# Grouped attention on eight NeuronCores: score slots issued in pairs instead of one by one

**Profiler page.** One profiled execution on the slowest core, in us unless ns is written; L12 is line 12 of the kernel. 1 busy time (PEld: TensorE's weight loads), 2 busy tenths in 40 slices (PEclk: granted clock), 3 DMA queues, 4 the chain that ended last, 5 costly groups with the idle time before them and its releaser, 6 DMA issues.

```text
span 3903.5 us, 59874 instructions; the slowest of 8 cores (3868.8 to 3903.5 us)
## 1 busy us (share of the span) xinstructions
PE 3631.9 (93%) x21853; PEld 1872.1 (48%) x22269; DVE 1491.2 (38%) x2444; ACT 1465.2 (38%) x2047; POOL 440.6 (11%) x508
## 2 busy tenths in 40 slices
PE   1899999998689999999998999998999999999998
PEld 0345545454345555555543555554444444444443
DVE  2546332326223333323246333334333255533325
ACT  1314401017467776110144665555310152340013
POOL 2003000003012221000030000012000020200002
PEclk9789999999789999999999999999999999999999
DMA  9152353412000002443211111012343321121212
GB/s 207 29 82 33 50 92 55 71 22 60 12 6 5 3 17 50 71 86 60 41 22 42 32 26 26 23 28 39 60 87 66 59 44 33 33 39 33 44 33 87
DMA packets 42682, 186.10 MB, mean 48 GB/s; under 512 B 3872, under 2 KB 5152, under 8 KB 31776
## 3 DMA queue, kind: packets, MB, share of 16 engines
q0 software_dynamic: 28656, 149.43, 21.7%
q1 hardware_dynamic: 13744, 32.81, 2.6%
HBM read 323.27 MB, written 8.39 MB: 85 GB/s over the span
## 4 chain that ended last, share of the span: by engine, by line
PE 84%; ACT 5%; DVE 4%; issue 4%; DMA 2%; POOL 0%; DVEq 0%; ACTq 0%; SPq 0%; POOLq 0%; another core or an unknown queue 0%
PE PS L995 33%; PE PS L1007 15%; PE PS L965 9%; PE PS L1095 6%; PE PS L1075 3%; PE PS L976 3%; PE PS L1058 3%; PE PS L1065 3%; ACT PR L1293 2%; PE PS L1119 2%; DMA ADA<-ada 1%; PE PS L1197 1%; PE PS L1021 1%; DVE T L1384 1%; PE PS L1209 1%
## 5 line engine op out<-in xcount | busy, mean ns | idle before, releaser
L995 PE MATMUL PS<-H,W 128*128 128x512 bf16 (+1 forms) x6203 | 1296.6, 368 | 13.9 <-ACT H L1241 6.6
L995 PEld LDWEIGHTS PS<-H,W 128*128 128x128 bf16 x6336 | 618.1, 98 | 676.5 <-issue 13.3
L1265 ACT ACTIVATE S<-PS 128x512 f32<-128x512 f32 (+1 forms) x396 | 226.4, 572 | 1428.1 <-PE PS L995 1428.0
L1293 ACT ACTIVATE PR<-PS 128x1024 bf16<-128x1024 f32 (+1 forms) x584 | 590.0, 1016 | 319.6 <-PE PS L1075 206.1
L1355 DVE SCALAR_TENSOR_TENSOR XT<-PS,MOD,XT 128x512 f32<-128x512 f32 (+1 forms) x672 | 483.7, 723 | 560.0 <-PE PS L1007 286.4
L1007 PE MATMUL PS<-G,W 128*128 128x512 bf16 (+1 forms) x3098 | 657.3, 369 | 7.8 <-ACT H L1226 3.9
L1429 DVE TENSOR_TENSOR G<-S,PS 128x512 bf16<-128x512 f32 (+1 forms) x396 | 260.5, 658 | 1015.2 <-PE PS L995 973.5
L1007 PEld LDWEIGHTS PS<-G,W 128*128 128x128 bf16 x3168 | 308.4, 98 | 330.7 <-issue 6.1
L965 PE MATMUL PS<-H,W 128*128 128x512 bf16 (+1 forms) x1692 | 382.8, 387 | 8.8 <-ACT H L1241 6.1
L965 PEld LDWEIGHTS PS<-H,W 128*128 128x128 bf16 x1728 | 175.1, 102 | 208.9 <-issue 83.1
L1384 DVE TENSOR_TENSOR T<-XT,RS 128x512 f32<-128x512 f32 (+1 forms) x296 | 211.6, 744 | 71.1 <-ACT RS L1236 58.7
(11 more groups left out here) (122 smaller groups left out, 2633.7 us busy)
## 6 DMA issues: line engine op xcount, KB each, us to landing
W<-weights POOLq DMA_DIRECT2D x83, 1024.0 KB, 12.1
ADA<-ada POOLq DMA_DIRECT2D x96, 512.0 KB, 6.2
ROPE<-rope SPq DMA_DIRECT2D x28, 512.0 KB, 3.5
XT<-x SPq DMA_DIRECT2D x4, 2048.0 KB, 26.6
out<-XT SPq DMA_DIRECT2D x8, 1024.0 KB, 4.2
W<-weights POOLq DMA_DIRECT2D x9, 512.0 KB, 10.4
W<-weights POOLq DMA_DIRECT2D x4, 832.0 KB, 7.4
W<-weights POOLq DMA_DIRECT2D x4, 768.0 KB, 13.3
```

The costliest lines, as they stand in the source:

```text
L995: mm = pe.matmul(ps(item, n), W[SLOT[blk]][:, kk * step + o:kk * step + o + 128], hx(kk, n), start=kk == 0, stop=kk == 7)
L1265: act.activation(S[si % 2][:, 0:CH[n][1]], ps(item, n), AF.Silu).then_inc(*post("silu", ("silu", si), ("free", item)))
L1293: act.activation(PR[t % 2][:, :, 0:sz], PS[:, b:b + 2, 0:sz], AF.Exp, scale=S_GQA if u[0] == "g" else S_MLA).then_inc(*post("ex", ("ex", t ...
```

**Old kernel.**

- time, median of 3: 3895.73 us (3894.95 to 3899.11)
- profiled execution: 3905.04 us, span of its slowest core 3903.5 us
- spans of the 8 cores: 3868.8 to 3903.5 us
- TensorE busy: 3631.9 us (93%)
- ScalarE busy: 1465.2 us (38%)
- VectorE busy: 1491.2 us (38%)
- window 1170 to 1470 us: TensorE: 94.01, 94.62, 93.75 us busy of each 100, granted clock 1.00
- the same window: ScalarE: 79.50, 78.94, 78.89 us of each 100

**Task.**

```python
def attend(q, k, v, scale):
    s = jnp.einsum('bqkgd,btkd->bkgqt', q, k, preferred_element_type=jnp.float32) * scale
    p = jax.nn.softmax(s, axis=-1).astype(v.dtype)
    return jnp.einsum('bkgqt,btkd->bqkgd', p, v)

def gqa_mixer(h_ctx, h_lat, wq, wk, wv, q_norm_g, k_norm_g, wo, ang, ctx_out):
...
    q_l = apply_rope(q_l, ang)                      # q, k: after rmsnorm over the head
    k_l = apply_rope(k_l, ang)
    k_all = jnp.concatenate([k_c, k_l], axis=1)     # 256 + 2048 keys
    v_all = jnp.concatenate([v_c, v_l], axis=1)
    y_l = blocked_attend(q_l, k_all, v_all, GQA_SCALE).reshape(B, S, GQA_HEADS * GQA_HEAD_DIM) @ wo
...
```

**Patch.** Behind the first slot of a head, slots 1 and 2, 3 and 4, 5 and 6, 7 and 8 are taken in pairs: both scores, the first slot's first pieces, the product of the slot before the pair, the pieces between, the product of the pair's first slot, the last pieces. The exponential of a slot now waits by name for the product that read its buffer two slots before, and products post an event for it. The latent attention of layer 2 keeps its order and gets the same wait.

```diff
+    def slots2(a, b, x, y, z):
+
+
+        ts = []
+        for u, i, last in (a, b):
+            t = P.nxt("slot")
+            P.job(("S", u, i, t, last), [2 * (t % 2), 2 * (t % 2) + 1])
+            it.append(("S", u, i, t, last))
+            ts.append((u, i, t, last))
+        for f in x:
+            f()
+        drain()
+        for f in y:
+            f()
+        waiting.append(ts[0])
+        drain()
+        for f in z:
+            f()
+        waiting.append(ts[1])
...
-            for i in range(ns):
-                slot(u, i, i == ns - 1, [f for f in first[i] if f], [f for f in second[i] if f])
+            first = [[f for f in fs if f] for fs in first]
+            second = [[f for f in fs if f] for fs in second]
+
+            slot(u, 0, ns == 1, first[0], second[0])
+            for i in range(1, ns, 2):
+                slots2((u, i, False), (u, i + 1, i + 2 == ns), first[i], second[i] + first[i + 1], second[i + 1])
...
-                        if last and q % 2 == 1:
-                            mm.then_inc(*post("pe_pv", ("full", ("O", u, q // 2))))
+                        events = [("full", ("O", u, q // 2))] if last and q % 2 == 1 else []
+                        if q == CH[n][1] // 128 - 1:
+                            events.append(("pv", t))
+                        if events:
+                            mm.then_inc(*post("pe_pv", *events))
...
                     w.wait_ge(*done(("full", item)))
+                    if t >= 2:
+                        w.wait_ge(*done(("pv", t - 2)))
                     act.activation(PR[t % 2][:, :, 0:sz], PS[:, b:b + 2, 0:sz], AF.Exp,
```

**Effect.** Change in run time: +0.63%.

The kernel after takes 3921.14 us (median, 3919.43 to 3922.71), the kernel before in the same sittings 3896.03 us: ratio 1.0063, 95% interval 1.0046 to 1.008. It is slower by 25.1 us. The profiled execution spans 3892.8 to 3921.1 us over the cores. Some executions are several per cent longer, because the cores of one die are granted a lower clock; the times given are of executions without that, and the kernel with slots 1 and 2 paired, for which there are none, is judged only in a stretch where its granted clock was 1.00 on all cores.

The account below looks back on a forecast made before the run. TensorE was taken to set the pace in grouped attention, near its work. Added waits less removed ones gave net 0.4 to 0.7 us a head, over 32 heads +13 to +22 us; +13 taken: 3909 us, range 3890 to 3926 us.

Parts of the forecast that it names:

- TensorE near its work, so only waits move: Grouped attention: TensorE sets the pace, matmuls cost the same in either order, so only waits move; 11.6 us idle winnable.
- The output projection's first piece behind the turned head's copy: Output projection's first piece in each head: stands behind one product instead of a score and a product; about 0.3 us more.
- Score 2 behind exponential 0: Start of each head: score 2 instead of a product waits for late exponential 0; about 0.88 us idle for 0.44.
- Exponential 8 late through the product that frees its buffer: Last pair of a head: exponential 8 starts about 0.85 us later after its score, delaying norm work and next exponential 0.
- The sum: Walk through one grouped-attention head: net 0.4 to 0.7 us a head, +13 to +22 us in all, +13 taken.
- 0.22 us and part of 0.22 us less: Waits removed in each grouped-attention head: two of 0.11 us and part of one of 0.22 us.
- The number of heads: Grouped attention: the net price per head was applied to 32 heads of nine slots, giving +13 to +22 us.
- the forecast's other side: Grouped attention: early scores cover exponentials, extra conditions fall into pieces, most of 11.6 us goes: 3885 us; faster 0.14.

**Why the prediction was right, and where its sum was too small.**

The change made the kernel slower by 25.1 us (ratio 1.0063, interval 1.0046 to 1.008). The forecast was 3909 us, +13 us, in a range of 3890 to 3926 us; 3921 us lies in it, near its upper end.

**The main cause.** TensorE has the same work in both kernels, 12.04 us in a regular head of nine slots (one that no change of chunk disturbs), and pays for gaps. The pairing changed what stands between a piece of work on another engine and the TensorE instruction that needs it: in most places a score of 0.43 us that used to cover such a stretch now stands ahead of it. A regular head grew from 13.30 to 14.24 us, +0.94 us. Its gaps, counted from the start of one group of matmuls to the start of the next, less what the group takes:

| TensorE waits in a regular head, us | before | after |
|---|---|---|
| product 0 before, score 2 after: for exponential 0 | 0.45 | 0.78 |
| product 2: for exponential 2 | 0.11 | 0 |
| output projection's first piece: for the turned head's copy | 0.23 | 0.66 |
| score 8: for exponential 6, which reads its banks | 0 | 0.11 |
| product 7: for exponential 7 | 0.11 | 0.06 |
| norm's sum: for the residual's read of its bank | 0 | 0.31 |
| product 8: for exponential 8 | 0.22 | 0 |
| next head's first projection piece: for the norm's logarithm, which reads its bank | 0.13 | 0.26 |
| sum | 1.25 | 2.18 |

Kernels with one pair each split it: the new wait alone +0.11 us, and above it slots 1 and 2 +0.16, slots 3 and 4 +0.44, slots 5 and 6 0.00, slots 7 and 8 +0.29, together 1.00 us, near the 0.94 us of all at once. Between the first and the last output projection of grouped attention, 28 heads, this makes 415.1 us where it was 392.4, +22.7 us; three cores have 1.6 us more, from a stretch at a granted clock of 0.50 instead of 1.00 behind the last head.

**TensorE near its work, so only waits move: right.** The costs of scores and products stayed, 0.43 and 0.45 us, and the loss of a regular head lies in gaps, all but 0.01 us of it by the table.

**The output projection's first piece behind the turned head's copy: right, but mis-sized.** The forecast was 0.3 us a head more; the gap grew from 0.23 to 0.66 us, 0.43 us. There was a gap already, so the whole score that no longer covers it is paid. It is the largest single part. With all pairs kept and only the turning moved ahead by a product and a piece, its 28 waits (13.4 us as the profile lists them) vanished and a regular head fell to 13.81 us. The 0.43 us less are 0.66 us gone and 0.22 us new in front of the turning.

**Score 2 behind exponential 0: right.** Forecast 0.88 us of idle for 0.44 before, measured 0.78 for 0.45. With slots 1 and 2 alone paired the gap was the same (0.77 us), and a head paid only 0.16 us above the new wait, as product 2 no longer waited its 0.16 us.

**Exponential 8 late through the product that frees its buffer: right, but TensorE pays elsewhere.** The forecast had it 0.85 us later after its score, so that the norm's logarithm and the next head's exponential 0 come late and TensorE waits for the latter. It came 0.88 us later (1.57 us after its score instead of 0.69), released by product 6, and the logarithm queued behind it. But with slots 7 and 8 alone paired the next head's product 0 waited 0.45 us as without the pair, and with all pairs score 2 waited no longer than with slots 1 and 2 alone. The lateness shows as 0.13 us more in front of the next head's first projection piece, against 0.22 us saved at product 8. The head's 0.29 us come mainly from two gaps that the forecast had no term for: 0.37 us at the norm's sum and 0.17 us at score 8 (0.31 and 0.11 us with all pairs). At the norm's sum it is the copy's case again: between the last output projection piece and it stood a product, a score and a product, now two products, and the residual's read of the bank has not ended.

**The new wait itself: missed.** The forecast gave it no price. In single slots the order already fulfils it, and yet it put the exponential's start from 0.69 to 0.75 us after its score's. A kernel of the old order with this wait alone had 582 more instructions on a core, took 0.11 us more in each regular head, and measured 1.0017 times the kernel before (1.0004 to 1.003). The 0.11 us are the waits of products 2 and 7 for their exponentials, 0.16 us each instead of 0.11. The Trainium skill, Perfetto Trace Analysis, "Identifying Dependency Chains", says that instructions with waits on several engines may have EventSemaphore instructions inserted ahead of them that hold the further conditions. Here both conditions come from TensorE, and the count agrees that the second is an instruction of its own; these runs show 0.05 to 0.06 us for it.

**The sum: this step failed.** The forecast walked through one head slot by slot and gave 0.4 to 0.7 us for it, and the low end was taken because "a walk overstates waits that move together". The opposite held: 0.94 us against 0.7. The terms that it names, 0.44 and 0.3 us more, 0.22 us and part of 0.22 us less, come to only 0.3 to 0.5 us. It fell short by the mis-sized copy (0.13 us), the gaps at the norm's sum and at score 8 (0.42 us) and the one at the next head's projection piece (0.13 us), and score 2 came out 0.11 us smaller. The number of heads was off the other way: the price was put on 32, and the 28 between the first and the last output projection paid it, 0.81 us each on average, which is the 22.7 us; the part of grouped attention ahead of them, 117.0 to 120.4 us before and 115.3 to 120.6 us after, shows no loss. So the forecast of +13 us was half of the +25.1 us, and its range held by its width: even 0.7 us on 32 heads gives 3918 us, under the 3921 us measured.

**What the forecast's other side held.** That early scores cover the exponentials did happen: product 8 no longer waits the 0.22 us it did, and products wait for exponentials in 1.5 us in all, for 9.7 before. But the wait moved to the scores (15.1 us), as a second score needs banks that an exponential must free.

**A rival theory of the cost** was that pairing as such costs, the same for every pair. It falls: slots 5 and 6, where no copy or late exponential is near, pay 0.00 us in a regular head above the wait's own price, and slots 3 and 4 pay 0.44. The theory that only what stands ahead of a particular wait counts had put the segment with slots 5 and 6 alone paired at 391 to 394 us, and 398.0 us was measured. Of the 5.6 us above the kernel before, 2.7 are the new wait, 1.1 are waits for the residual's read in the first four heads, which carry two blocks of the context's output projection, and 1.7 are a stretch of 3.4 us at a granted clock of 0.50 instead of 1.00 behind the last head.

**Still open** is why that stretch comes in some executions and on some cores only: on all cores with slots 5 and 6 or 3 and 4 paired, on four with 7 and 8, on three of the kernel after, on one with the new wait alone, and on none of the kernel before. Latent attention, whose order is unchanged, took 1181.3 to 1187.0 us instead of 1179.7 to 1180.7. On cores with the same mean granted clock as before (0.996 and 0.994) it took 1.5 to 2.4 us more, and with the new wait alone 1.3 to 2.0 us more, so that is nearly all the new wait; the cores at 1186.5 to 1187.0 us had a lower clock there (0.990 to 0.991).

**What to carry to other kernels.**

Where the busiest engine is at its work nine tenths of the time, a new order is priced by its distances: for each result of another engine, add up what the busiest engine does between giving the input and needing the output, before and after, and compare with the time that the other engine takes (here 0.69 us for a copy, 0.75 us for a residual's read and 1.02 us for an exponential, each with its hand-overs). Do so for every bank that is handed back, also where nothing waits yet: the norm's sum had no gap before and 0.31 us after. Issuing the next scores early hides an exponential only if their banks are free; with two bank pairs and two probability buffers a second early score waits for the same exponential that the product did, and takes useful work behind the wait with it. A gap that repeats once a head is a sign of this; the Trainium skill, Perfetto Trace Analysis, "Optimization Strategy", reads the same gap over a stretch as a possible want of space for the next tile, and the 0.61 us noted at score 2 of head after head agrees, though more banks were not tried. And price the waits that an order needs, also those that never hold anything up.

**What the runs showed of the hardware that was not expected.**

A wait for a semaphore that has already been reached is not free on ScalarE: the exponential behind it starts 0.05 to 0.06 us later after its score (0.74 to 0.75 us instead of 0.69), although ScalarE idles there 0.29 us or more in both kernels. Each wait is an `EVENT_SEMAPHORE` instruction of its sequencer, and the kernel names the score's condition first: in the trace of the kernel with the new wait alone the instruction for the score's semaphore comes 0.12 us ahead of the exponential and the one for the fulfilled condition 0.06 us ahead of it, where before the score's came 0.06 us ahead. So the second is passed behind the first, though it was fulfilled earlier. Whether it would be free if it were named first was not tried.
